# Reading the moving operand and writing the sums back to front in all weight-stationary projection products

## What was changed

`back` turns the token axis of an access pattern around. It is put on the moving operand and on the output in every matmul that has projection weights stationary, so each sum still lands where it landed; within a matmul the last token is read and written first. Stationary operands, the order of matmuls, the waits, the layout of all tensors and every other engine's program stay as they were. `last_down` and the small products of the mixers and norms are not touched.

```diff
+            def back(x):
+
+                return x[:, ::-1]
+
             def tile(n, m, bank, rhs_hi, rhs_lo, first=True, last=True, tok=slice(0, T)):
...
-                o = ps[:, bank, tok]
+                o = back(ps[:, bank, tok])
                 for kk in range(rows(n)):
...
-                    pe.matmul(o, wh, rhs_hi[:, kk, tok], start=first and kk == 0, stop=False)
-                    pe.matmul(o, wl, rhs_hi[:, kk, tok], start=False, stop=False)
-                    ins = pe.matmul(o, wh, rhs_lo[:, kk, tok], start=False, stop=last and kk == rows(n) - 1)
+                    pe.matmul(o, wh, back(rhs_hi[:, kk, tok]), start=first and kk == 0, stop=False)
+                    pe.matmul(o, wl, back(rhs_hi[:, kk, tok]), start=False, stop=False)
+                    ins = pe.matmul(o, wh, back(rhs_lo[:, kk, tok]), start=False, stop=last and kk == rows(n) - 1)
...
-                                    o = ps[:, bank + 2 * z + m, tok]
+                                    o = back(ps[:, bank + 2 * z + m, tok])
...
-                        ins = pe.matmul(ps[:, bank + m, tok], w_, u_[:, kk, tok], start=kk == 0 and w_ is wh and u_ is uh,
+                        ins = pe.matmul(back(ps[:, bank + m, tok]), w_, back(u_[:, kk, tok]), start=kk == 0 and w_ is wh and u_ is uh,
...
-                            ins = pe.matmul(ps[:, bank, 0:T], w_, u_[:, kk, :], start=kk == 0 and w_ is wh and u_ is uh,
+                            ins = pe.matmul(back(ps[:, bank, 0:T]), w_, back(u_[:, kk, :]), start=kk == 0 and w_ is wh and u_ is uh,
...
-                                ins = pe.matmul(ps[:, 4 + m, :T], w_[:, 0, w], u_[:, kk, :], start=part == 0 and kk == 0,
+                                ins = pe.matmul(back(ps[:, 4 + m, :T]), w_[:, 0, w], back(u_[:, kk, :]), start=part == 0 and kk == 0,
```

More of the change, by code:

```diff
@@ L1850, in first_tiles @@
                                     wh, wl = w_hi[:, (n + z) % NW, w], lo_of(n + z)[:, (n + z) % NR, w]
-                                    o = ps[:, bank + 2 * z + m, tok]
+                                    o = back(ps[:, bank + 2 * z + m, tok])
                                     if lo_pass:
-                                        ins = pe.matmul(o, wh, u_lo[:, kk, tok], start=False, stop=kk == KD - 1,
+                                        ins = pe.matmul(o, wh, back(u_lo[:, kk, tok]), start=False, stop=kk == KD - 1,
                                                         skip_group_check=True)
                                     else:
-                                        pe.matmul(o, wh, u_hi[:, kk, tok], start=kk == 0, stop=False, skip_group_check=True)
-                                        pe.matmul(o, wl, u_hi[:, kk, tok], start=False, stop=False, skip_group_check=True)
+                                        pe.matmul(o, wh, back(u_hi[:, kk, tok]), start=kk == 0, stop=False, skip_group_check=True)
+                                        pe.matmul(o, wl, back(u_hi[:, kk, tok]), start=False, stop=False, skip_group_check=True)
                 ins.then_inc(s_used, count)
```

## The computation

```python
def swiglu(x, w_gate, w_up, w_down):          # 1024 x 2816, 1024 x 2816, 2816 x 1024
    return (jax.nn.silu(x @ w_gate) * (x @ w_up)) @ w_down

for i in range(DEPTH):                        # DEPTH = 2
    y = swiglu(rms_norm(h, g[0]), ffn_w_gate[i, 0], ffn_w_up[i, 0], ffn_w_down[i, 0])
    h = h + 0.5 * rms_norm(y, g[1])
    u = rms_norm(h, g[2])
    y = mixer(u)                              # layer 0: u @ ab_w_in (1024 x 4104) ... mixed @ ab_w_out
    h = h + rms_norm(y, g[3])                 # layer 1: u @ cd_w_in (1024 x 2304) ... mixed @ cd_w_out
    y = swiglu(rms_norm(h, g[4]), ffn_w_gate[i, 1], ffn_w_up[i, 1], ffn_w_down[i, 1])
    h = h + 0.5 * rms_norm(y, g[5])
return h[:, N_META:]
```

## Where the time went without the edit

| | before |
|---|---|
| median time | 1083.66 us (1083.39 to 1083.93) |
| span of the profiled execution | 1081.8 us |
| TensorE busy with matmuls | 1069.1 us, 99%, 8599 matmuls |
| weight loads busy | 1040.2 us, 96% |
| VectorE / ScalarE busy | 704.9 us (65%) / 545.2 us (50%) |
| granted TensorE clock, mean | 0.999 |

### One profiled run, no edit

One profiled execution on the slowest core, in us unless ns is written; L12 is line 12 of the kernel. 1 busy time (PEld: TensorE's weight loads), 2 busy tenths in 40 slices (PEclk: granted clock), 3 DMA queues, 4 the chain that ended last, 5 costly groups with the idle time before them and its releaser, 6 DMA issues.

```text
span 1081.8 us, 19375 instructions
## 1 busy us (share of the span) xinstructions
PE 1069.1 (99%) x8599; PEld 1040.2 (96%) x8599; DVE 704.9 (65%) x780; ACT 545.2 (50%) x635; POOL 1.6 (0%) x13
## 2 busy tenths in 40 slices
PE   9999999999999999999999999999999999999997
PEld 8999999999999999999999999999999899999986
DVE  6755654488997777665547765564488868766552
ACT  5644443477555765433545634334465766544441
POOL 0000000000000000000000000000000000000000
PEclk9999999999999999999999999999999999999999
DMA  9656556858751445655553655455643344666451
GB/s 316 198 186 189 185 169 165 162 117 193 149 167 45 154 143 172 191 164 176 176 188 119 207 183 182 160 180 181 195 142 117 117 134 161 194 192 212 160 175 40
DMA packets 173072, 180.02 MB, mean 166 GB/s; under 512 B 7508, under 2 KB 165804, under 8 KB 172988
## 3 DMA queue, kind: packets, MB, share of 16 engines
q1 hardware_dynamic: 172668, 177.66, 54.3%
q10 hardware_dynamic: 320, 1.11, 0.3%
HBM read 177.05 MB, written 1.71 MB: 165 GB/s over the span
## 4 chain that ended last, share of the span: by engine, by line
PE 88%; DVE 6%; ACT 2%; DMA 2%; issue 1%; SPq 0%; DVEq 0%; ACTq 0%
PE ps L1819 23%; PE ps L1821 23%; PE ps L1820 23%; PE ps L1925 5%; PE ps L1908 2%; PE ps L1910 2%; PE ps L1909 2%; PE ps L1856 2%; PE ps L1892 1%; PE ps L1853 1%; PE ps L1857 1%; PE ps L2050 1%; DMA a_dram<-dN 1%; DVE w_lo L1195 1%; ACT w_hi L733 1%
## 5 line engine op out<-in xcount | busy, mean ns | idle before, releaser
L1819 PE MATMUL ps<-u,w_hi 128*128 128x272 f32 (+1 forms) x1648 | 472.4, 287 | 1.4 <-DVE w_lo L1195 1.0
L1821 PE MATMUL ps<-u,w_hi 128*128 128x272 f32 (+1 forms) x1648 | 468.5, 284 | 0.0
L1820 PE MATMUL ps<-u,w_lo 128*128 128x272 f32 x1296 | 371.4, 287 | 0.0
L1195 DVE TENSOR_TENSOR w_lo<-raw,w_hi 128x2048 fp32r<-128x2048 f32 (+1 forms) x129 | 285.7, 2237 | 80.2 <-ACT w_hi L733 80.2
L1819 PEld LDWEIGHTS ps<-u,w_hi 128*128 128x128 f32 x1648 | 310.2, 188 | 3.5 <-ACT yT L862 1.2
L1821 PEld LDWEIGHTS ps<-u,w_hi 128*128 128x128 f32 x1648 | 310.2, 188 | 0.0
L733 ACT ACTIVATE w_hi<-raw 128x2048 fp32r<-128x2048 f32 (+1 forms) x129 | 240.2, 1871 | 124.6 <-PE ps L1821 122.9
L1820 PEld LDWEIGHTS ps<-u,w_lo 128*128 128x128 f32 x1296 | 244.1, 188 | 0.3
L1821 PE MATMUL ps<-hid,w_hi 128*128 128x272 f32 x528 | 151.3, 287 | 0.0
L1819 PE MATMUL ps<-hid,w_hi 128*128 128x272 f32 x528 | 151.3, 286 | 0.0
L1820 PE MATMUL ps<-hid,w_lo 128*128 128x272 f32 x528 | 151.3, 286 | 0.0
(11 more groups left out here) (353 smaller groups left out, 1182.4 us busy)
## 6 DMA issues: line engine op xcount, KB each, us to landing
raw<-ffn_w_up SPq DMA_DIRECT2D x33, 1024.0 KB, 5.4
raw<-ffn_w_gate SPq DMA_DIRECT2D x32, 1024.0 KB, 5.4
raw<-ffn_w_down SPq DMA_DIRECT2D x24, 896.0 KB, 5.0
raw<-ab_w_in SPq DMA_DIRECT2D x16, 1024.0 KB, 14.0
raw<-ffn_w_down SPq DMA_DIRECT2D x12, 1024.0 KB, 5.1
raw_far<-ffn_w_gate SPq DMA_DIRECT2D x11, 1024.0 KB, 5.1
raw_far<-ffn_w_up SPq DMA_DIRECT2D x11, 1024.0 KB, 5.3
raw<-cd_w_in SPq DMA_DIRECT2D x9, 1024.0 KB, 5.5
```

What stands on the lines that cost most here:

```text
L1195: dve.tensor_tensor(dst, src, w_hi[:, n % NW, 0:rows(n) * CB].bitcast(F32), ALU.subtract)\
L1819: pe.matmul(o, wh, rhs_hi[:, kk, tok], start=first and kk == 0, stop=False)
L1820: pe.matmul(o, wl, rhs_hi[:, kk, tok], start=False, stop=False)
L1821: ins = pe.matmul(o, wh, rhs_lo[:, kk, tok], start=False, stop=last and kk == rows(n) - 1)
```

## On the chip

Change in run time: +1.3%.

| | before | after |
|---|---|---|
| median time | 1083.66 us (1083.39 to 1083.93) | 1098.07 us (1097.87 to 1098.28) |
| ratio, 95% interval | | 1.0134 [1.0104, 1.0163] |
| span of the profiled execution | 1081.8 us | 1096.5 us |
| granted TensorE clock, mean | 0.999 | 0.998 |

A forecast was written before the change was run, and what follows sets the result against it. The prediction took TensorE, through its matmul pitch, to bound the kernel. From 1083.7 us, an indifferent direction with a lean of half a nanosecond, 4 us of gain, gave 1079 us, range 1022 to 1126 us.

The forecast's parts named there:

- the pitch is what counts: TensorE in steady windows: time between matmul starts sets kernel time; 123.5 ns at 272 columns, 113.3 ns at 256.
- the other engines have slack: VectorE and ScalarE, in a steady window, were taken to be about half idle while matmuls fill TensorE.
- 8 us on a nanosecond of pitch: Projection matmuls on TensorE: about 7,900 by estimate, so one nanosecond each is about 8 us, all on the path.
- the prediction's bound on the gain: Projection matmuls: if all extra time vanished, 7,900 x 9.5 ns = 75 us would go, leaving about 1009 us.
- a clash of the moving read with the weights' read: Matmuls beside weight loads: may cause the extra time, about 10 ns at 272 columns; direction could help or hurt.
- memories indifferent to direction: Projection matmuls' reads and sum writes: direction changes nothing; taken as likeliest, with a small lean to a gain.
- a lean of half a nanosecond to a gain: Matmul pitch: half a nanosecond less, 4 us gained, giving 1079 us.
- The strongest way to the slower side: Projection matmuls: streams placed for forward reads meet badly, or descending writes pay; 5 ns more each, 40 us, 1124 us.
- a price on descending writes: Writes of the sums: descending writes pay at each line; an alternative ground for the 5 ns more per matmul.

## Afterwards

### Why the prediction was wrong

**The cause.** The kernel became 14.4 us slower because TensorE's moving operand, read last token first, meets the read of the next weights worse than it did before. Every 272-column matmul starts 125.0 ns after the last one and no longer 123.3, every 256-column one 118.5 ns and no longer 113.3. With only the read turned around the kernel took 1098.08 us, all of the loss; with only the write turned around it took 1083.2 us, none of it. With the write alone turned each of four long windows held as many matmuls as before. And it is a matter of the two reads together: with the activation rows left alone and all weights moved by 128 bytes, the forward pitch went from 123.3 to 126.6 ns and the backward one from 125.0 to 124.4; moved together, the forward pitch stayed 123.3. The layout of the kernel before fits forward reads: with the moving row at 0, 64, 128 and 192 bytes past a multiple of 256 and the weights left where they were, forward takes 126.6, 123.3, 125.3 and 126.6 ns, and the kernel stands on the 123.3. Backward takes 125.2, 125.0, 124.4 and 124.4 ns: more even, better than forward at three places, but worse at the one in use.

**What bounds the kernel.** The prediction said that TensorE bounds it, that the pitch is what counts, and that the other engines have slack. That held: matmul busy time rose by 15.4 us, the median by 14.4, and no other engine's work changed (VectorE was busy for 704.9 us and then 704.8).

**How much a nanosecond is worth.** The prediction put 8 us on a nanosecond of pitch, from 7,900 products. Counted by shape, the trace holds 6,144 products with 272 columns and 1,248 with 256, 7,392 together, 83 in 100 with 272 columns and not 88. So a nanosecond is worth 7.4 us, and the prediction's bound on the gain, all time over one column per cycle (10.0 ns and 6.7 ns a product), is 61.4 + 8.3 = 69.7 us and not 75. At the measured steps the products make 6,144 x 1.67 ns + 1,248 x 5.2 ns = 10.3 + 6.5 = 16.8 us. That is 2.4 us over what was lost; the product is an upper sum, since it takes every projection matmul to be paced by the one before it. The starts of the norm sums in the two traces show where this did not hold. Each of the first three SwiGLUs grew by 2.5 or 2.6 us, as its 1,584 products at 1.67 ns would have it. The first mixer, with 960 such products between small ones, took 172.4 us before and 172.7 after: 0.3 us for an expected 1.6. That is over half of the 2.4 us.

**The step that failed.** The prediction named both outcomes, a clash of the moving read with the weights' read that direction changes, and memories indifferent to direction. It took the second as likeliest, with a lean of half a nanosecond to a gain, because both patterns stay dense. Direction was indifferent for the write (ratio 1.0008) and not for the read: 1.7 ns more at 272 columns and 5.2 ns more at 256. The lean had nothing behind it, and its sign was wrong: a gain of 4 us was forecast and 14.4 us were lost. That the measured time still lay within 1022 to 1126 us, and within 2% of the kernel before, which had the largest chance (0.36), is owed to the width of both. The source of the kernel had a hint the other way: activation rows start at 64 past a multiple of 256 by a constant, and rows and low weights of the last SwiGLU are shifted by constants of their own. Such constants suggest a layout chosen for one direction of reading. That is a hint and not a proof; the proof is the pitch measured at the four places.

**The strongest way to the slower side** was named with the right mechanism, streams that suit forward reads and now meet badly, and was mis-sized: 5 ns a matmul and 1124 us, where it was 1.7 ns for 272 columns and 5.2 ns for 256 columns, 1098 us. Its other half, a price on descending writes, is nil (ratio 1.0008 [0.9997, 1.0018] with the write alone turned).

**The bound on a gain**, 113.3 ns for 272 columns and about 1009 us, was never near. In no arrangement tried does a 272-column matmul take under 123.3 ns in a steady stretch. The Trainium skill, "TensorE: Matmul & The Clock Gate", section "Back-to-back issue gap", gives N/2.4 + 2.5 ns as the gap of isolated matmuls, without the weight loads of a real stream, by estimate 115.8 ns at 272 columns; here, with a weight load beside each matmul, the steady pitch is 7.5 ns above that at the best place and 10.8 ns above at the worst.

**What stays open.** Which addresses collide, what the remaining 10 ns over one column per cycle are, and why the 256-column case is hit three times as hard, were not settled. That the reads clash inside the memory is an inference from how the pitch follows their relative start; no trace shows the clash itself. Only steps of 64 bytes were tried. The last of 272 tokens lies 1084 bytes behind the first, so a row read backward begins 60 bytes past a multiple of 64 in every run: whether a shift by a few bytes would bring a backward read to 123.3 ns, or whether it keeps a cost of its own (its best place is 1.1 ns above the best forward one), is open. No run turns the weights' read around.

### What to carry to other kernels

Where a profile shows TensorE saturated with a steady pitch above one column per cycle, look at where the moving rows and the weights start modulo 256 bytes before touching the order of work: here a shift of either by 64 to 192 bytes took a matmul with 272 columns from 123.3 to between 125.3 and 126.6 ns, up to 2.7%. This was seen with 4-byte operands, 128x128 weights and moving rows of 272 and 256 columns; no other shape was tried. Direction and placement are one choice, to be tested together: at the place in use the turned read lost 1.7 ns, at the three others it would have won 0.9 to 2.2 ns. The cheap way to test is one kernel whose stages differ in place and direction, read by counts in 100 us windows, in which a tenth of a per cent is visible.

### What the runs showed of the hardware

- TensorE's two reads from SBUF, the on-chip memory that holds activations and weights, are not independent in this kernel. The Trainium skill, "TensorE: Matmul & The Clock Gate", section "Step-by-step: what each phase is for", states two independent read ports, so that loading the next weights "doesn't steal SBUF read bandwidth from the running matmul". The trace differs: moving only the weights by 128 bytes took the pitch of unchanged moving reads from 123.3 to 126.6 ns. The measurement decides.
- The pitch went with the relative start of the two operands, in steps of 64 bytes modulo 256: forward 126.6, 123.3, 125.3 and 126.6 ns at 0, 64, 128 and 192. It was the same to within 0.1 ns whether the rows or the weights had been moved, and 123.3 ns again when both were moved together by 64 or by 128 bytes.
- The cost is not in proportion to the width: at the place in use 256 columns take 113.3 ns and 272 columns 123.3 ns forward, 16 columns for 10 ns, where one column per cycle would make it 6.7. Backward the same step is 6.5 ns (118.5 to 125.0). The low weights of the 256-column products lie 128 bytes further on, so width and layout differ at once here.
- Sums written to PSUM in descending order cost nothing: 813 matmuls in 100 us either way, and a ratio of 1.0008 [0.9997, 1.0018] over the kernel.
